# One scan step in every attention round of the two mixers, in place of two in three

### What does this kernel compute?

```python
attn_l = block_attention(q_l, k_all, v_all)          # softmax(q k / 8) v, keys of ctx and lat
for dt_bias, a_log, reverse in (fwd, bwd):
    # h_t = exp(dt_t A) h_{t-1} + dt_t B_t x_t,  y_t = C_t h_t, in chunks of 128
    y_c, h_ctx_final = ssd_scan(flip(xs_c), flip(d_c), A, flip(B_c), flip(C_c), h0)
    y_l, _ = ssd_scan(flip(xs_l), flip(d_l), A, flip(B_l), flip(C_l), h_ctx_final)
    ...
y = rmsnorm((y_fwd + y_bwd + d_skip * xs) * silu(z), ssd_norm)
out_l = concatenate([attn_l, y]) @ w_out
```

### Which lines change?

The condition that left the scan out of every third round is dropped, so each round now steps every live generator once. Work, operands and sizes stay as they are.

```diff
         n = 0
         while halves:
             for g in list(halves):
-                if n % 3 == 2 and g is not halves[0]:
-                    continue
                 if next(g, "end") == "end":
                     halves.remove(g)
                     scan_over.append(g)
```

### What does the profiler show before the change?

The page is one execution under the profiler, slowest core; times in us unless marked ns, Lnnn a source line. Parts: engine busy times, 40 slices in busy tenths (PEclk is TensorE's granted clock), DMA queues, the critical chain, the costliest instruction groups (busy, mean ns, idle before and its releaser), DMA issues.

```text
span 2691.0 us, 32004 instructions
## 1 busy us (share of the span) xinstructions
PE 2577.4 (96%) x12838; PEld 2088.7 (78%) x12838; DVE 2113.8 (79%) x2499; ACT 1500.4 (56%) x1682; POOL 109.5 (4%) x145
## 2 busy tenths in 40 slices
PE   7999999999999899998999999999999999999997
PEld 4766777887877678877888778888888888888886
DVE  4666567876667678777787667899999999999998
ACT  4443464355454453455434446667777676767675
POOL 4024000000001100000000000000000000000000
PEclk9999999999999999997999999999999999999999
DMA  8544466876452268632696430899999999999994
GB/s 285 189 177 150 164 222 236 311 285 216 134 219 95 71 219 314 240 106 95 237 327 227 150 126 17 319 372 361 355 365 366 352 366 363 362 354 369 367 363 189
DMA packets 290441, 675.22 MB, mean 251 GB/s; under 512 B 16726, under 2 KB 113158, under 8 KB 271344
## 3 DMA queue, kind: packets, MB, share of 16 engines
q1 hardware_dynamic: 285152, 664.35, 67.9%
q0 software_dynamic: 4272, 7.72, 1.1%
q10 hardware_dynamic: 864, 1.06, 0.1%
HBM read 671.98 MB, written 1.10 MB: 250 GB/s over the span
## 4 chain that ended last, share of the span: by engine, by line
PE 81%; DVE 10%; ACT 6%; DMA 2%; issue 1%; SPq 0%; POOL 0%; ACTq 0%; DVEq 0%
PE psum L557 23%; PE psum L559 23%; PE psum L558 22%; PE psum L76 7%; DVE wslot_r L567 2%; PE psum L397 1%; PE psum L2205 1%; PE psum L3178 1%; PE psum L1773 1%; DVE cacc L76 1%; ACT whi_r L76 1%; DVE dslot_r L567 1%; ACT Pk L76 1%; DMA wslot<-in_w_in 1%; ACT ysb L76 1%
## 5 line engine op out<-in xcount | busy, mean ns | idle before, releaser
L567 DVE TENSOR_TENSOR wslot_r<-wslot,whi_r 128x2048 fp32r<-128x2048 f32 (+2 forms) x116 | 255.9, 2215 | 68.7 <-ACT whi_r L76 68.4
L557 PE MATMUL psum<-whi_r,xhi_r 128*128 128x512 f32 (+1 forms) x752 | 294.1, 391 | 6.5 <-DVE xlo_r L567 4.7
L559 PE MATMUL psum<-whi_r,xlo_r 128*128 128x512 f32 (+1 forms) x752 | 289.2, 385 | 0.0
L558 PE MATMUL psum<-wslot_r,xhi_r 128*128 128x512 f32 (+1 forms) x736 | 282.1, 383 | 0.0
L76 ACT ACTIVATE whi_r<-wslot 128x2048 fp32r<-128x2048 f32 (+1 forms) x114 | 212.9, 1880 | 50.5 <-DMA wslot<-in_w_up 26.5
L567 DVE TENSOR_TENSOR ring_r<-ring,arena_r 128x2048 fp32r<-128x2048 f32 x84 | 191.5, 2288 | 19.5 <-ACT arena_r L3137 19.2
L567 DVE TENSOR_TENSOR wslot_r<-wslot,arena_r 128x2048 fp32r<-128x2048 f32 x85 | 194.2, 2288 | 15.6 <-ACT arena_r L3137 15.1
L567 DVE TENSOR_TENSOR ring_r<-ring,wide_r 128x2048 fp32r<-128x2048 f32 x84 | 191.7, 2288 | 16.5 <-ACT wide_r L3137 16.3
L3137 ACT ACTIVATE arena_r<-ring 128x2048 fp32r<-128x2048 f32 x84 | 160.6, 1920 | 73.0 <-PE psum L559 44.3
L3137 ACT ACTIVATE arena_r<-wslot 128x2048 fp32r<-128x2048 f32 x85 | 162.8, 1920 | 67.3 <-PE psum L559 43.7
L567 DVE TENSOR_TENSOR wslot_r<-wslot,wide_r 128x2048 fp32r<-128x2048 f32 x83 | 189.5, 2288 | 13.4 <-ACT wide_r L3137 12.9
(11 more groups left out here) (552 smaller groups left out, 6257.2 us busy)
## 6 DMA issues: line engine op xcount, KB each, us to landing
wslot<-in_moe_w_gate SPq DMA_DIRECT2D x29, 2048.0 KB, 8.0
ring<-in_moe_w_down SPq DMA_DIRECT2D x29, 2048.0 KB, 8.4
dot<-in_w_dots SPq DMA_DIRECT2D x112, 512.0 KB, 5.9
wslot<-in_moe_w_up SPq DMA_DIRECT2D x28, 2048.0 KB, 8.9
ring<-in_moe_w_up SPq DMA_DIRECT2D x28, 2048.0 KB, 8.6
ring<-in_moe_w_gate SPq DMA_DIRECT2D x27, 2048.0 KB, 8.9
wslot<-in_moe_w_down SPq DMA_DIRECT2D x27, 2048.0 KB, 8.4
dslot<-in_w_mod SPq DMA_DIRECT2D x42, 1024.0 KB, 4.8
```

The costliest lines, as they stand in the source:

```text
L557: t.matmul(out_, hi, w_hi, start=start, stop=False)
L558: t.matmul(out_, hi, w_lo, start=False, stop=False)
L559: return t.matmul(out_, lo, w_hi, start=False, stop=stop)
L567: return v.tensor_tensor(one_pass(lo), src, one_pass(hi), ALU.subtract)
```

### How long did it take before?

| | us |
|---|---|
| median of 3 runs | 2687.46 (2687.11 to 2690.49) |
| profiled execution | 2692.3, span 2691.0 |
| TensorE busy (PE) | 2577.4, 96% |
| VectorE busy (DVE) | 2113.8, 79% |
| ScalarE busy (ACT) | 1500.4, 56% |
| GpSimd busy (POOL) | 109.5, 4% |

### What did the forecast say?

The prediction took the mixed part as close to TensorE-bound, the part behind it not. Moved rounds gave +7 us, table loads took back about 4, new waits added 2 to 3: net about +5.5, so 2693 us, range 2685 to 2701.

### Faster or slower?

The kernel now needs 1.0% more time.

The changed kernel takes 2714.64 us (median of 4 runs, 2711.2 to 2719.36), the kernel before 2687.28 us in the same job. The ratio is 1.0101, with a 95% interval of 1.008 to 1.0123: about 27 us slower.

A forecast was written before the change was run, and what follows sets the result against it.

The forecast's parts named there:

- 11 rounds carry 16.5 us of TensorE out of the mixed part: Layer 0's mixer: 11 attention rounds at 1.5 us of TensorE each leave the part shared with the scan.
- 7 rounds carry 6.7 us out of layer 1's: Layer 1's mixer: 7 attention rounds at 0.96 us of TensorE each leave the part shared with the scan.
- 2 to 3 us that the prediction allowed for new waits: Denser scan: fewer attention matmuls to put over its waits for VectorE, such as 1.24 us on dec; adds 2 to 3 us.
- close to TensorE-bound: Mixed parts before the change: TensorE busy 87.88 of 94 us in layer 0, 42.97 of 48 in layer 1.
- The price behind the scan: Attention alone: 11 rounds at 1.85 us cost 20 us in layer 0, 7 at 1.47 us cost 10 us in layer 1.
- the table loads' 4 us: Two table loads of 1.28 us, in the per-round figures but coming once per layer; takes about 4 us back.
- The DMA reading: Layer 0 behind the scan: DMA already 86% busy, and the chain waits 4.67 us for a modulation weight.
- The way to the other side: Scan's chain, not TensorE, paces the mixed part; most of 11 us idle goes: about 2682 us; faster by over 0.2%: 0.12.

### Why the prediction missed

The prediction was 2693 us, a loss of 5.5 us; the loss is 27 us. Below, the mixed part of a mixer is the stretch in which attention and scan are both stepped, to the end of the scan's last large product (32 matmul records that end each token tile's scan); the part behind it has attention alone, with modulation products between.

**Cause of the measured time.** Stepping the scan in every round takes attention matmuls out of TensorE's waits for the scan's states and decay masks. TensorE then idles there for up to 3.6 us (2.3 us ahead of a large product), and its granted clock falls from 0.95 to 0.83 in layer 0's mixed part and from 0.89 to 0.77 in layer 1's. With 23 and 15 dummy products (identity times identity, of no use) in these waits, the clock is back at 0.98 and 1.00, and the changed kernel takes 2696.05 in place of 2714.64 us. Beside the kernel before in the same job the loss falls from 27.4 to 9.6 us, so about 18 of the 27 us are the clock. The dummies add nothing but TensorE work, and in the order before they cost 5 to 6 us.

In layer 0 the time is in slow work more than in waiting: TensorE idles for 7.3 of the mixed part's 93 us, where it was 6.1 of 94. In layer 1 it is both: 9.1 of 51 us, where it was 5.0 of 48.

The Trainium skill, TensorE: Matmul & The Clock Gate, section "HAM oscillation — how this bites in real kernels", describes such a loop: the clock falls in the waits of each pass, and the next pass starts at half rate. The trace agrees in part: four of the six large products took 5.5 to 7.1 us, the two others kept to 3.79 us. The page's example waits for DMA; here it is VectorE.

**The step that failed.** "11 rounds carry 16.5 us of TensorE out of the mixed part", and 7 rounds carry 6.7 us out of layer 1's. The time per matmul was taken as fixed, and the sum had no term for the clock, although the rows before the change already showed 0.95 and 0.89 there. In fact the mixed part of layer 0 shrank by 1.3 us, and that of layer 1 grew by 3.5 us, with some 11 and 7 fewer rounds of attention in them. (2.5 us of layer 0's come from a fall of the clock ahead of the first changed step, which the profiled execution of the changed kernel had and that of the kernel before had not; without them it shrank by 3.9 us.) With the clock held by dummies they shrank by 11.1 and 6.8 us, 17.9 in all, beside 23.2 us less the 2 to 3 us that the prediction allowed for new waits; what the dummies themselves cost there is not known.

**What held.** That layer 0's mixed part is close to TensorE-bound before the change: 10.9 us of dummies lengthened it by some 5.6 us, and the rest filled idle time. In layer 1, 7.1 us of dummies left the length as it was (61.8 and 61.5 us), so a part of its busy time was work at the lower clock. The price behind the scan: 20 us less half of the table loads' 4 us in layer 0, and 10 us less the other half in layer 1, were forecast; 17.9 and 8.2 us were measured. At a held clock the time is 2696 us, inside the range given, 2685 to 2701 us.

**The DMA reading.** The prediction named DMA, 86% busy, and the 4.67 us wait for a modulation weight beside the price behind the scan. The changed kernel's chain has three such waits, of 4.7 to 6.0 us, but TensorE idles for these weights for only 2.8 us in all. In the changed kernel with dummies, loading the last 12 weights in 64 of 2048 columns took that part only from 41.8 to 38.4 us and the whole from 2696.05 to 2694.83 us, which is within its scatter; in the kernel before it took that part from 25.0 to 24.7 us. These waits are mostly in place of other waits: with them gone, the attention's own steps and the modulation products fill TensorE one after the other for 22 us of it.

**The way to the other side.** The rival was that the scan's own chain paces the mixed part and that most of its idle time goes. Layer 0's tiles did move closer, from 16.5 and 17.1 us to 15.0 us where the clock stayed up, but even with the clock held the part behind the scan costs more than that gives: 16.8 - 11.1 us in layer 0 and 8.2 - 6.8 us in layer 1 are 7.1 us, beside the 9.6 us measured.

What stays open: the dummies' own cost in the changed kernel is not known, so the clock's share may be over 18 us. With two modulation products more in the mixed part, the changed kernel's mixed part in layer 0 was some 10 us longer (106.8 us, where it was 96.3); their own TensorE time and that of the turning that moved with them are about 4 us, and 3 us more are a longer wait for the scan's states (4.42 us, where it was 1.39).

### What carries over to other kernels?

Two streams that share TensorE are worth interleaving at the rate at which one fills the other's waits. Here, front-loading the scan, the stream with more dependencies, stripped these waits of their filler and left the attention to run alone. When a change takes TensorE work out of a stretch with short waits, price what is left at both clock levels, and look at the granted clock of that stretch first in the trace after. A few dummy products in the waits then help to tell clock from waiting: here they won back 18 us where the waits were empty and cost 5 to 6 us where they were filled.

### What did the runs show of the hardware?

In the changed kernel, waits of 1.2 to 3.6 us with work on both sides of them went with falls of TensorE to its lower level: the large product after a wait of 2.30 us took 7.09 us, and one after a wait of 1.16 us took 5.45 us. Another, after a wait of 1.05 us, kept to 3.79 us. And behind one and the same wait of 2.7 us, which all eight profiled kernels have at the same place with the same TensorE work ahead of it, 16 transposes took 1.94 us in three of them and 2.76 to 3.54 us in five. So the length of a single wait does not decide it.

A stretch that shows TensorE 92% busy (85.70 of 93 us) can hold a large share of slow work: with the clock held, the same stretch of the mixer had 46 matmul records more, the dummies, and 81.35 us of busy time.
